# A streaming encoder layer on eight cores: half of the frame transposes move from TensorE to DMA

### What does this kernel compute?

```python
h = rms_norm(x, norm_g)
proj = jnp.einsum('btd,de->bte', h, w_in)             # D_MODEL 1024 -> 2560
u, g_pool, v_a, v_b, g_conv = jnp.split(proj, [...], axis=-1)   # 512 each
pooled = multiscale_pool(u_ext, p0, T)                 # windows 2, 4, 8, 16
pool_out = silu(g_pool) * (einsum(pooled, pool_mix) * pool_scale)
v = v_a * sigmoid(v_b)
c = causal_dwconv(v_ext, dw_w, dw_b)                   # 31 taps
c = silu(layer_norm(c, ln_g, ln_b)) @ pw_w + pw_b
conv_out = silu(g_conv) * c
y = x + concat([pool_out, conv_out]) @ w_out           # then a final rms_norm
```

### What was edited?

Frames 8 to 15 are transposed by DMA from `HG` to `HT`, issued by SyncE; their TensorE transposes and ScalarE copies go. SyncE waits for all eight before it issues shuffle 0. `HG` has seven slots for four. On TensorE v of quad 1, channel 2, is placed ahead of the halo projections; the orders of ScalarE, VectorE and GpSimd follow.

```diff
-NHG = 4
+NHG = 7
+        def wait_ht(e, p):
+            if p == 'h' or p < 8:
+                e.wait_ge(ht, p)
+            else:
+                e.wait_ge(d_ht[p], 0)
...
             pe_u_tile(1, 2)
-            pe_trans(8)
             pe_u_tile(1, 3)
             pe_u_release()
             pe_v(1, 0)
-            pe_trans(9)
             pe_v(1, 1)
             pe_trans('h')
-            pe_trans(10)
-            pe_trans(11)
+            pe_v(1, 2)
             pe_proj_h('vbh', MVB, 64)
             pe_proj_h('vah', MVA, 64)
             for c in range(4):
                 pe_u(2, c)
-                pe_trans(12 + c)
             pe_proj_h('uh', MU, 64)
             pe_u(3, 3)
             pe_u(3, 2)
-            pe_v(1, 2)
+            pe_v(1, 3)
             pe_u(3, 1)
             pe_u(3, 0)
-            pe_v(1, 3)
...
         def dve_pool_init():
-            for p in (12, 13, 14, 15):
-                landed(dve, ('t', p))
+            for p in range(8, NPH):
+                dve.wait_ge(d_ht[p], 0)
...
+            dve_hg(13)
+            dve_v(1, 2)
+            dve_hg(14)
             dve_v_h()
-            dve_hg(13)
-            dve_hg(14)
             dve_hg(15)
-            dve_pool_samples()
             dve_counts()
             dve_conv_samples(0)
             dve_conv_samples(1)
+            dve_pool_samples()
             dve_pool_init()
...
+        def sp_ht(p):
+            q, pq = p // 4, p % 4
+            sp.wait_ge(cast_d, 11)
+            sp.wait_ge(hg, p)
+            d_ht[p].inc(sp.run(nc.sync.dma_start_transpose, out=HT[:, q, :, pq * 128:(pq + 1) * 128],
+                               in_=HG[hg_slot[p]][:]), 0)
...
             d_cconv.inc(sp.run(nc.sync.dma_start, out=VS32[:].rearrange("p c s t -> p (c s t)"), in_=cconv_d), 0)
+            for p in range(8, NPH):
+                sp_ht(p)
+            for p in range(8, NPH):
+                sp.wait_ge(d_ht[p], 0)
             sp_shuffle(0)
```

More of the change, by code:

```diff
@@ L153, in emit_program @@
         HG = []
-        for k in range(NHG):
+        for k in range(4):
             t, o = at(o, "HG%d" % k, (128, 1024), BF16)
@@ L160, in emit_program @@
         PSB, o = at(o, "PSB", (128, 2, 32), F32)
+        for k in range(4, NHG):
+            t, o = at(o, "HG%d" % k, (128, 1024), BF16)
+            HG.append(t)
         PL, z = at(z_a, "PL", (128, 4, NPH, TAU), BF16)
@@ L260, in emit_program @@
         d_wtab = [sig("d_wtab%d" % s, 16) for s in range(4)]
+        d_ht = {p: sig("d_ht%d" % p, 16) for p in range(8, NPH)}
         d_vw = [sig("d_vw%d" % s, 16) for s in range(2)]
@@ L318, in wk @@
             return WIN[:, m, k * 128:(k + 1) * 128]
-        hg_order = list(range(9)) + ['h'] + list(range(9, 16))
+        hg_order = list(range(9)) + ['h'] + list(range(9, NPH))
         hg_slot = {p: i % NHG for i, p in enumerate(hg_order)}
@@ L371, in pe_proj @@
             for j in range(4):
-                pe.wait_ge(ht, 4 * q + j)
+                wait_ht(pe, 4 * q + j)
             for k in range(8):
@@ L624, in act_sq @@
             if p in hg_before:
-                landed(act, ('t', hg_before[p]))
+                if hg_before[p] in d_ht:
+                    act.wait_ge(d_ht[hg_before[p]], 0)
+                else:
+                    landed(act, ('t', hg_before[p]))
             sq.inc(act.run(nc.scalar.activation, out=HG[h][0:n, :], in_=xa(p), func=AF.Square, scale=1.0 / 32.0,
@@ L634, in act_ht @@
             else:
-                if p >= 8:
-                    act.wait_ge(cast_d, 11)
                 q, pq = p // 4, p % 4
@@ L823, in scalar_program @@
             act_ht(7)
-            act_sq(9)
-            act_ht(8)
             act_sq('h')
@@ L828, in scalar_program @@
                 act_u(1, c)
+            act_sq(9)
             act_sq(10)
             act_th(1, 0)
-            act_ht(9)
             act_sq(11)
@@ L835, in scalar_program @@
             act_ht('h')
-            act_ht(10)
-            act_ht(11)
+            act_sq(13)
+            act_th(1, 2)
+            act_sq(14)
             act_v_h()
[L839 to L843, removed]
-            act_sq(15)
[L845 to L849, removed]
+            act_sq(15)
+            for c in range(4):
+                act_u(2, c)
             act_u_h()
@@ L852, in scalar_program @@
             act_u(3, 2)
-            act_th(1, 2)
+            act_th(1, 3)
             act_u(3, 1)
             act_u(3, 0)
-            act_th(1, 3)
             for c in range(4):
@@ L1185, in vector_program @@
             dve_v(0, 3)
-            for p in (6, 7, 8, 9, 'h', 10):
+            for p in (6, 7, 8, 'h', 9, 10):
                 dve_hg(p)
@@ L1202, in vector_program @@
             next(steps)
+            dve_v(1, 3)
             next(steps)
-            dve_v(1, 2)
             next(steps)
-            dve_v(1, 3)
             next(steps)
@@ L1341, in gpsimd_program @@
                 pool_cast(m)
-            for p in range(4, 10):
+            for p in (4, 5, 6, 7, 8, 'h', 9, 10, 11, 12, 13):
                 pool_root(p)
@@ L1346, in gpsimd_program @@
                              op0=ALU.mult), 0)
-            for p in ('h', 10, 11, 12, 13, 14):
-                pool_root(p)
+            pool_root(14)
+            pool_root(15)
             pool_halo(0)
-            pool_root(15)
             d_pmw.inc(pool.run(nc.gpsimd.dma_start, out=PMW[:], in_=pmw_d), 0)
```

### What did one profiled run look like?

How to read it: one execution, slowest core, us unless ns; L and a number is a source line. 1 busy time by engine, 2 the same in 40 slices (tenths; PEclk the granted TensorE clock), 3 DMA queues, 4 the chain that set the end, 5 groups by cost and what they waited for, 6 DMA issues and landing times.

```text
span 273.8 us, 4615 instructions; the slowest of 8 cores (271.0 to 273.8 us)
## 1 busy us (share of the span) xinstructions
PE 250.6 (92%) x1759; PEld 137.9 (50%) x1786; DVE 176.1 (64%) x288; ACT 152.3 (56%) x271; POOL 54.4 (20%) x105
## 2 busy tenths in 40 slices
PE   4478998798999999999999899999999999999991
PEld 1366448655644454444566554544544554554440
DVE  1642244365499999999985654355665657457883
ACT  2464348859822098753299925835624561562374
POOL 0335623354500000006100002101211120131331
PEclk9999999999999999999999999999999999999998
DMA  6999999400599967546698019341344642455435
GB/s 142 299 336 326 352 307 342 156 1 4 108 134 149 198 161 158 84 116 126 135 166 169 0 25 230 130 156 60 117 132 153 231 153 79 169 215 161 167 153 230
DMA packets 23336, 44.70 MB, mean 163 GB/s; under 512 B 9681, under 2 KB 13521, under 8 KB 23186
## 3 DMA queue, kind: packets, MB, share of 16 engines
q1 hardware_dynamic: 21538, 39.23, 47.3%
q0 software_dynamic: 1488, 4.85, 11.8%
q10 hardware_dynamic: 288, 0.33, 0.3%
HBM read 38.32 MB, written 10.93 MB: 180 GB/s over the span
## 4 chain that ended last, share of the span: by engine, by line
PE 82%; ACT 5%; DMA 5%; issue 2%; DVE 2%; POOL 1%; SPq 1%; ACTq 0%
PE PS L50 82%; DMA XA<-xp 5%; DVE HG L50 2%; ACT HG L50 2%; ACT HT L50 1%; POOL STAT L50 1%; SPq L50 1%; ACT U L50 0%; ACT TH L50 0%; ACT WT L50 0%; ACT XF L50 0%; DVE XR L50 0%; ACT SGP L50 0%; ACT HTH L50 0%; ACT JUNKB L50 0%
## 5 line engine op out<-in xcount | busy, mean ns | idle before, releaser
L50 PE MATMUL PS<-HT,WIN 128*128 128x512 bf16 (+1 forms) x813 | 145.6, 332 | 4.2 <-ACT HT L50 1.8
L50 PEld LDWEIGHTS PS<-HT,WIN 128*128 128x128 bf16 x832 | 70.8, 99 | 67.9 <-ACT HT L50 2.6
L50 ACT ACTIVATE JUNKB<-XR 128x1024 bf16<-128x1024 f32 (+1 forms) x20 | 17.7, 886 | 46.6 <-DVE XR L50 46.6
L50 ACT ACTIVATE WT<-WTAB,PP 128x384 bf16<-128x384 f32 x64 | 33.9, 605 | 4.7 <-DMA WTAB<-wtab 4.7
L50 DVE TENSOR_TENSOR XR<-PS,XR 128x512 f32<-128x512 f32 x32 | 22.0, 688 | 20.5 <-PE PS L50 20.4
L50 PE MATMUL PS<-WOUT,MIXC 128*128 128x512 bf16 x125 | 32.5, 379 | 0.2
L50 PE MATMUL PS<-WOUT,PL 128*128 128x512 bf16 x124 | 32.3, 379 | 0.2
L50 POOL TENSOR_SCALAR STAT<-STAT 128x1 f32<-128x1 f32 (+1 forms) x33 | 10.2, 310 | 105.6 <-ACT JUNKB L50 70.8
L50 DVE SCALAR_TENSOR_TENSOR HG<-XA,STAT,GB 128x1024 bf16<-128x1024 f32 x16 | 21.3, 1331 | 14.4 <-POOL STAT L50 14.3
L50 ACT ACTIVATE HT<-PS 128x1024 bf16<-128x1024 bf16 x16 | 16.3, 1026 | 12.7 <-PE PS L50 12.7
L50 ACT ACTIVATE HG<-XA 128x1024 bf16<-128x1024 f32 x16 | 16.9, 1058 | 8.8 <-DMA XA<-xp 7.0
(11 more groups left out here) (107 smaller groups left out, 258.3 us busy)
## 6 DMA issues: line engine op xcount, KB each, us to landing
XA<-xp SPq DMA_DIRECT2D x16, 512.0 KB, 15.4
XR<-xp SPq DMA_DIRECT2D x16, 512.0 KB, 3.8
STG<-w_in SPq DMA_DIRECT2D x12, 512.0 KB, 15.8
yp<-XR SPq DMA_DIRECT2D x12, 512.0 KB, 2.6
vdram<-VST SPq DMA_DIRECT2D x4, 520.0 KB, 4.6
VS<-vdram SPq DMA_DIRECT2D x4, 520.0 KB, 6.8
WIN<-w_in POOLq DMA_DIRECT2D x2, 1024.0 KB, 17.0
WOUT<-w_out POOLq DMA_DIRECT2D x1, 2048.0 KB, 19.1
```

The source lines that it names most:

```text
L50: ins = fn(*args, **kw)
```

### How long did it take before?

| | us |
|---|---|
| median of 3 runs | 275.06 (274.72 to 276.26) |
| profiled execution: time, span of its slowest core | 274.89, 273.8 |
| busy: TensorE matmul, VectorE, ScalarE, GpSimd | 250.6, 176.1, 152.3, 54.4 |
| chain that ended last | 82% TensorE, 5% ScalarE, 5% DMA |
| DMA busy share, 60 to 70 us and 70 to 80 us | 0.01 and 0.86 |

### What did the forecast say?

TensorE was taken to set the pace where the change acts. From 275.06 us, 4.3 us gained on its path and 1.3 us of added stall gave 272.0 us, range 268.5 to 279.0.

### What happened to the run time?

New time over old: 1.0346, so slower.

The changed kernel took 284.66 us (median of 4 runs, 283.79 to 285.86) against 275.06 for the kernel before (median of 3): ratio 1.0346, 95% interval 1.0303 to 1.0388. It is slower by about 9.6 us. Some runs fell into a slower state, in which cores of one die show a lower granted clock; all medians and ratios here are of the other runs. The profiled execution took 285.31 us, its slowest core (core 1) 284.3.

The account below looks back on a forecast made before the run.

Parts of the forecast that it names:

- the last transpose lands near 72: DMA transposes before u of quad 3: last tile normalised about 68 us, 2.3 to 3.4 us each, landing just when wanted (about 73).
- The gain of 4.3 us on TensorE: TensorE's path: eight PE transposes gone, 3.4 us, plus the 0.95 us HTH wait filled by v of quad 1.
- The stall behind the weight tables: Tables queue behind shuffle 0, starting some 4 us later; ScalarE's next tanh waits behind them; TensorE stalls 1.3 us.
- The rival named as strongest: Transposes one after another at 3.4 us or more, u of quad 3 stalls 6 us: about 281 us; slower overall 0.28.

### Why was the prediction wrong?

**The main cause.** The kernel became 9.6 us slower because the DMA transpose of the last frame tile took 18.5 us to land (17.0 to 18.5 on the eight cores) where the others took 3 to 6: the 2 MB load of the gate weights, issued by GpSimd half a microsecond before it, filled the DMA engines. TensorE stood 14.7 us in front of the u projection of quad 3, and the granted clock, fallen to 0.50 meanwhile, cost some 3.0 us more. With that load held until the transpose had landed, the kernel took 274.1 us instead of 284.7, and no transpose on any core took over 7.6 us. With half of the load held, the wait was 8.2 us and the time 278.6.

**The step that failed: "the last transpose lands near 72".** It was put together from the last tile normalised at about 68 us and 2.3 to 3.4 us for one transpose, half the landing time of the kernel's 520 KB moves. Both parts were near for a transpose by itself: the tile was ready at 66.9, and four of the other seven took 3.0 to 3.3 us (the remaining three 4.6 to 5.7). The last one landed at 85.5, not 72. The forecast priced it on idle DMA engines and did not ask what else is issued then. The trace before had the answer. DMA was busy 0.01 from 60 to 70 us and 0.86 from 70 to 80, and the landing time of 6.8 us that the forecast halved is a median of four moves. The one of them issued beside the gate weights, at 73.9 us, took three times as long (issues of 65 to 80 us: queue, count, size, us to landing):

```profile
VS<-vdram SPq DMA_DIRECT2D x1, 520.0 KB, 21.9
```

In GpSimd's program the gate weights follow the root of frame 15, and that root also releases the last normalised tile. So load and last transpose start together wherever they move. Before, the last tile took no harm, since its transpose was TensorE's.

**The gain of 4.3 us on TensorE** (eight transposes of 0.42 us and the 0.95 us wait for the halo tile's copy, both read on core 6) was there, and larger: on core 1, compared with itself, 6.9 us were gained before u of quad 3 could start. Eight times 0.44 us is 3.5 (two u projections began 2.17 us apart with a transpose between them, 1.73 without). Another 2.6 us are TensorE's idle time in that stretch before, waits for normalised tiles and for ScalarE, of which nothing was left; ScalarE lost eight copies and had seven slots to work ahead in. The remaining 0.8 us were not traced, and how the 2.6 us divide between the copies, the slots and the new order was not tried.

**The stall behind the weight tables, put at 1.3 us,** was the right mechanism, too small. In the changed kernel the larger wait hid it. With the gate weights moved it showed: the tables landed at 95.8 us and the tanh behind them kept TensorE 2.46 us and VectorE 7.75 us. Issuing the tables ahead of the transposes as well took the ratio to the kernel before from 0.9962 to 0.9781, 1.8% or 5.0 us, in which TensorE's 2.46 us are about half; the other half was not followed. Whether tables first would help the kernel before by itself was not tried.

**The rival named as strongest,** transposes slow one after another for 281 us, came near the time by luck: seven of eight were quick, and the time came back when a load was moved, not a transpose. Holding shuffle 0 back until the transposes had landed did not make the loss either: without the hold the kernel took 285.1 us, and with the hold kept but the load moved 274.1.

### What carries over to other kernels?

A transfer moved to DMA has to be priced with whatever other engines will issue in the same microseconds, not on the engines as the trace before shows them: look in each program for what follows the event that releases it, and read the landing times of the nearest moves one by one, since a median hides the one that ran beside a load. Where a waiting engine needs a transfer of small packets, keep bulk loads of large packets on another queue off it, or issue them when it has landed. And when work leaves the critical engine, check which loads (here the weight tables) were timed to its old pace.

### What did the runs show of the hardware?

- Two queues with work shared the DMA engines by packets, not by bytes: 289 packets each, but 0.07 MB for one and 0.57 MB for the other in the same 4 us. Before that, the queue with the transpose got far fewer packets (43 against 231 from 68 to 72 us), which stays open.
- After the 14.7 us in which TensorE did nothing, the clock stayed at 0.50 into the new work (mean 0.54 from 85.5 to 92 us) and cost some 3.0 us.
